# A hybrid recurrent decoder step: the rank projection on rows without the norm's root, rotary by copies, weights split early

## Chip, cores and metric

One core of a Trainium2 chip. The metric is the device time of one execution in microseconds; several executions are timed and their median is taken. Times from a trace are from one profiled execution of the kernel.

## What is computed

Two layers over 544 tokens: a prompt of 512, and eight sampled sequences of 4 tokens. The model width is 1024. All data is f32. Cut to what matters here:

```python
def _layer(x, pos, ...):
    h = _rmsnorm(x, norm_mix)                  # x * rsqrt(mean(x*x) + eps) * gain
    u = h @ w_in                               # one projection, its columns split:
    # u_a: 1536 columns r, k, v and 256 rank columns (wl, al, gl) of the RWKV-7 branch
    #      xm = u + mu * (u of the token before - u); then the recurrence
    # u_b: 2048 columns q, k, v, gate of the retention branch; q and k get rotary:
    qb, kb = _rope(qb, pos), _rope(kb, pos) * 128 ** -0.5
    # u_c: 2048 columns of the HGRN2 branch; u_g: 3072 columns, three merge gates
    p = einsum('btcw,cwd->btcd', stack(o_a, o_b, o_c), w_branch)
    x = x + sum(sigmoid(u_g) * p, branches) @ w_out
    gt, up = split(_rmsnorm(x, norm_ffn) @ w_ffn_in)
    return x + (silu(gt) * up) @ w_ffn_out

def _rope(x, pos):                             # halves of 64 of each head of 128
    return concatenate([x1 * cos - x2 * sin, x1 * sin + x2 * cos])
```

A final RMSNorm gives y. The states of the recurrences are outputs too.

## The kernel before

Channels lie on the 128 partitions and the 544 tokens on the free axis: `X` is 8 row tiles of 128 x 544. A PSUM tile (`P0`, `P1`, `Q0`, `Q1`) has two banks, 272 tokens in each. The f32 projections are made of fp32r products: a weight and a row are each split into a high part and the rest, and `three_products` (line 643 is its matmul) issues high x high, high x low and low x high, two matmuls of 272 columns each. So a *step* (one weight tile of 128 x 128 on one row tile) is 6 matmuls, and a projection to 128 columns is 8 steps.

The weights stream through a ring `W` of four slots, loaded by SP in the order of use (`load`). GpSimd splits each tile in two passes: the high part (line 501, `TENSOR_SCALAR`) and the low part (line 503, `TENSOR_TENSOR`). Inside the layers' first half the high part goes to one of four places of 512 columns in `WS`, and the low part to `WR`. In the merge, `out` and the two FFN projections a tile has one of three places `SW`: 0 is `WS`, 1 and 2 lie in the work area `BIG`. `SPLIT_TURNS` says which use takes which place; GpSimd waits on `split_used` of a place until TensorE has done with it. SP, GpSimd, TensorE, ScalarE and VectorE each run a program of their own in a fixed order, tied by semaphores.

A layer runs so:

- `norm1`. ScalarE squares the row tiles (line 1131), VectorE sums them (line 1475), TensorE multiplies the sum by a matrix of 1/128 (`norm`, line 693), ScalarE makes the root `RSTD` by Ln and Exp (lines 1136 and 1138), VectorE makes row tile x gain x root (line 1500), ScalarE rounds it to the high part `HH` (line 1158), and VectorE takes the difference as low part (line 1484).
- The rank projection `lora`: t0 and t1, 8 steps each. ScalarE spreads the results into `UP` (lines 1143 to 1145), VectorE mixes neighbouring tokens (lines 1514 to 1528, 1508, 1510), ScalarE applies Tanh and Sigmoid (`TW`, `TG`, line 1175). Then the first r, k, v tiles N0, N1, N2.
- Four stages, one for each 128 columns of the branches. TensorE's order in a stage: project B0; the rank products zw, za, zg; B1; the sum of squares `ss`, on which the key normalisation and the chunk decays hang (VectorE's line 1584 reads it); G0, B2, B3; then the many small jobs of the chunked recurrence, with *filler* steps of other projections (`fill`, tiles C0 to C3, G1.., N0 to N2 of the next stage) between them. In the small jobs lies the inversion by doubling: I1 to I4 and M1 to M4, where TensorE makes products, and ScalarE and VectorE take them from PSUM.
- Rotary of q (`UB[:, 0:TOK]`) and k: TensorE multiplies by a signed permutation `K["swap"]` (line 700, uses `B_ropeq` after M1 and `B_ropek` after M3), VectorE does u x cos, swapped x sin and the sum (`cosine`, `sine`, `rotated`).
- The gates' logits are stored to DRAM tile by tile (ScalarE, `gate`). In the merge, for each of 8 output tiles, three projections of 4 steps (b00, b01, b02, b10, b11, b12, four turns); SP loads the gate tiles back into `SG`; ScalarE takes the sigmoid; VectorE multiplies, adds to `M`, and makes its low part. `X` waits in DRAM during the stages and is loaded back by ScalarE's queue at the start of the merge.
- `out` (8 tiles), residual, `norm2` in the shadow of `ffn1` (44 tiles), and `ffn2`, the down projection, in two halves of 4 output tiles, 11 turns of two row tiles each. After half 0 VectorE clears the sum and adds the squares of row tiles 0 to 3; after half 1 those of 4 to 7. `norm1` of the next layer follows, and after the last layer the final norm and the output.

At the start SP loads x, the mean matrix, eps, `LPAR`, `PAR` and `SHINL`, waits for all, loads fourteen small constants, then the weights. GpSimd loads five large constants and two inputs.

## Time and profile before

| | |
|---|---|
| median of 3 runs | 2747.41 us (2746.34 to 2748.84) |
| the profiled execution | 2749.1 us |
| its span, first to last instruction | 2747.4 us |
| mean granted TensorE clock | 0.984 of full speed |
| TensorE matmul / weight load busy | 95% / 90% of the span |
| VectorE / ScalarE / GpSimd busy | 47% / 25% / 50% |

In the rows, PE is TensorE's matmuls, PEld its weight loads, DVE VectorE, ACT ScalarE, POOL GpSimd, SP SyncE; an engine's name with q is its instruction queue. A row in order of time gives the start (us from the span's start), the length of the merged piece, engine, line, operation, what it writes and reads, how many instructions are merged, and in brackets the idle time before it and what ended this. Matmuls overlap, so the length of a piece is a little more than the distance to the next.

### The profile page before, as it was taken

How to read it: one execution, taken by the hardware profiler on the slowest of the kernel's cores; microseconds unless marked ns; L12 is line 12 of the kernel's file. 1: busy time of each engine (PE TensorE's matmuls, PEld its weight loads, DVE VectorE, ACT ScalarE, POOL GpSimd, SP SyncE). 2: the span in 40 equal slices, each digit the busy share in tenths (PEclk: the TensorE clock that was granted, in tenths of full speed). 3: DMA queues.
4: the chain of work that ended last, by engine and by line, in shares of the span. 5: the costliest groups of instructions: out<-in, count | busy, mean ns of one | idle time of the engine just before them, and what ended most of it. 6: DMA issues, size and time to landing. Idle time of an engine off the chain costs nothing.

```text
span 2747.4 us, 66281 instructions
## 1 busy us (share of the span) xinstructions
PE 2619.6 (95%) x25812; PEld 2485.5 (90%) x25812; DVE 1283.0 (47%) x1830; ACT 685.2 (25%) x1196; POOL 1368.4 (50%) x1179
## 2 busy tenths in 40 slices
PE   5999999999999999999979999999999999999996
PEld 4989889899899999999978898998998999999996
DVE  4535535345246633336455353452463556333454
ACT  3322323223224211112132142231332322110122
POOL 4425446255255655556653461552553466555564
PEclk9999999999999999999989999999999999999998
DMA  4213122122126322212321221221221453222122
GB/s 172 66 41 103 55 68 95 34 88 76 37 92 210 116 85 84 91 58 81 100 89 51 76 90 33 88 78 37 93 66 54 145 164 100 92 84 87 59 84 81
DMA packets 84542, 233.61 MB, mean 85 GB/s; under 512 B 12176, under 2 KB 16288, under 8 KB 83312
## 3 DMA queue, kind: packets, MB, share of 16 engines
q1 hardware_dynamic: 66672, 188.40, 21.6%
q10 hardware_dynamic: 14112, 29.63, 2.8%
q0 software_dynamic: 3552, 12.56, 1.4%
q8 instruction: 164, 2.69, 0.4%
q14 instruction: 42, 0.34, 0.0%
HBM read 198.57 MB, written 31.98 MB: 84 GB/s over the span
## 4 chain that ended last, share of the span: by engine, by line
PE 79%; DVE 9%; PEld 4%; issue 3%; ACT 2%; DMA 2%; POOL 1%; SPq 0%; DVEq 0%; PEldq 0%; ACTq 0%; POOLq 0%
PE psP L643 43%; PE psQ L643 14%; PE psQ L707 10%; PEld psP L643 3%; PE psQ L700 3%; PE psQ L982 2%; PEld psQ L643 1%; PE psQ L955 1%; PE psP L972 1%; PE psP L707 1%; DMA W<-in_w_br 1%; PE psQ L947 1%; PE psP L966 1%; DVE BIG L1561 1%; DVE BIG L1510 1%
## 5 line engine op out<-in xcount | busy, mean ns | idle before, releaser
L501 POOL TENSOR_SCALAR WS<-W 128x512 fp32r<-128x512 f32 (+1 forms) x392 | 293.8, 749 | 842.9 <-PEq L637 446.9
L643 PE MATMUL psP<-HH,WS 128*128 128x272 f32 x2496 | 552.5, 307 | 28.1 <-DVE HL L1484 19.7
L643 PE MATMUL psP<-HH,WR 128*128 128x272 f32 x2240 | 470.0, 292 | 0.0
L643 PE MATMUL psP<-HL,WS 128*128 128x272 f32 x2240 | 469.9, 292 | 0.0
L643 PE MATMUL psP<-BIGR,WS 128*128 128x272 f32 x2976 | 425.4, 292 | 21.1 <-POOL WS L503 10.9
L643 PEld LDWEIGHTS psP<-HH,WS 128*128 128x128 f32 x2496 | 395.1, 192 | 51.7 <-issue 29.8
L643 PEld LDWEIGHTS psP<-BIGR,WS 128*128 128x128 f32 x2976 | 393.7, 190 | 29.8 <-issue 15.9
L503 POOL TENSOR_TENSOR WR<-W,WS 128x512 fp32r<-128x512 f32 x280 | 391.4, 1398 | 23.4
L643 PE MATMUL psQ<-BIGR 128*128 128x272 f32 x2848 | 388.7, 288 | 0.0
L643 PEld LDWEIGHTS psQ<-BIGR 128*128 128x128 f32 x2848 | 369.5, 188 | 0.2
L643 PEld LDWEIGHTS psP<-HL,WS 128*128 128x128 f32 x2240 | 359.3, 192 | 0.0
L643 PEld LDWEIGHTS psP<-HH,WR 128*128 128x128 f32 x2240 | 357.8, 193 | 0.0
L707 PE MATMUL psQ<-BIG 64*64 64x64 f32 (+1 forms) x5696 | 273.6, 232 | 28.8 <-DVE BIG L1657 8.0
L707 PEld LDWEIGHTS psQ<-BIG 64*64 64x64 f32 x5696 | 220.1, 134 | 76.1 <-issue 58.3
L503 POOL TENSOR_TENSOR BIGR<-W,BIGR 128x512 fp32r<-128x512 f32 (+1 forms) x128 | 233.2, 1822 | 10.7
L503 POOL TENSOR_TENSOR WS<-W,WS 128x512 fp32r<-128x512 f32 (+1 forms) x112 | 215.6, 1925 | 9.4
L501 POOL TENSOR_SCALAR BIGR<-W 128x512 fp32r<-128x512 f32 (+1 forms) x128 | 102.6, 801 | 184.4 <-PEq L637 152.1
L1484 DVE TENSOR_TENSOR UBR<-BIG,BIGR 128x544 fp32r<-128x544 f32 x88 | 127.5, 1453 | 135.7 <-ACT BIGR L1158 135.2
L643 PE MATMUL psP<-BIGR 128*128 128x272 f32 x864 | 142.9, 288 | 0.0
L1158 ACT ACTIVATE BIGR<-BIG 128x544 fp32r (+1 forms) x112 | 71.4, 656 | 219.1 <-PE psQ L643 215.4
L643 PEld LDWEIGHTS psP<-BIGR 128*128 128x128 f32 x864 | 122.0, 189 | 0.0
L1187 ACT ACTIVATE BIG<-psQ 128x64 f32<-128x64 f32 (+5 forms) x184 | 61.3, 333 | 241.9 <-PE psQ L707 232.9
(281 smaller groups left out, 3276.2 us busy)
## 6 DMA issues: line engine op xcount, KB each, us to landing
W<-in_w_stage SPq DMA_DIRECT2D x88, 512.0 KB, 3.7
W<-in_w_f SPq DMA_DIRECT2D x88, 512.0 KB, 3.7
W<-in_w_gate SPq DMA_DIRECT2D x48, 512.0 KB, 3.9
W<-in_w_f SPq DMA_DIRECT2D x88, 256.0 KB, 2.6
gates_waiting<-GB ACTq DMA_DIRECT2D x48, 272.0 KB, 4.3
BIG<-gates_waiting SPq DMA_DIRECT2D x48, 272.0 KB, 3.0
W<-in_w_br SPq DMA_DIRECT2D x48, 256.0 KB, 2.7
W<-in_w_out SPq DMA_DIRECT2D x16, 512.0 KB, 3.7
```

Of the source, the lines that this page charges most:

```text
L501: pool.tensor_scalar(high, src, 1.0, 0.0, ALU.mult, ALU.add).then_inc(high_part[q], 1)
L503: pool.tensor_tensor(low, src, high, ALU.subtract).then_inc(split[q], 1)
L643: mm = pe.matmul(out[:, a, 0:HT], a_, x_[:, a * HT:(a + 1) * HT], start=(first and n == 0), stop=(last and n == 2))
L700: mm = pe.matmul(b[:, a, 0:HT], weights, src[:, a * HT:(a + 1) * HT], start=True, stop=True)
L707: mm = pe.matmul(out[q], a[q], b[q], start=start, stop=stop, skip_group_check=True)
L947: mm = pe.matmul(b[:, 0, c * P:(c + 1) * P], KTK[n][:, c * P:(c + 1) * P], vt[:, c * P:(c + 1) * P], start=True, stop=True)
L955: mm = pe.matmul(b[:, a], KTK[n][0:DEC, SEQ:SEQ + P], VMB[n][0:DEC, a * 512:(a + 1) * 512], start=True, stop=True)
L966: pe.matmul(o, vt[:, c * P:(c + 1) * P], ATT[n][:, c * P:(c + 1) * P], start=True, stop=(c == 0))
L982: mm = pe.matmul(b[:, 0, c * P:(c + 1) * P], KS[:, c * P:(c + 1) * P], q[:, c * P:(c + 1) * P], start=True, stop=True)
L1158: act.activation(v, src, ACT.Copy).then_inc(rows_high, 1)
L1187: act.activation(dst, src, kw.pop("func", ACT.Copy), **kw).then_inc(emptyof(ph, use), 1)
L1484: tt(v, src, high, ALU.subtract).then_inc(rows_split, 1)
```

## The change

It has five parts.

1. **Rank projection.** t0 and t1 run on rows x times gain, without the root (`TH`, `TL`, which lie in `H2H` and `HL`). ScalarE makes the high part (`plain_rows`), VectorE the low part in one pass (`plain_low`). Row tiles 0 to 3 are made in the second half of the down projection of the layer before, a row in each of turns 1 to 4 there. TensorE does the first four steps of t0 and t1, then the last four of t0, then `norm`, then the rest of t1. VectorE multiplies the spread results by the root. N0 and N1 are projected together, step by step. ScalarE makes the rows' high parts (`high_h`) after it has spread the rank results.
2. **Rotary.** The two products with `swap` go away. ScalarE copies each half of q and k to the other half of `T[4]`, the sign moves into the sine table, and VectorE does the rest in two products and a sum, now around I4 and M4.
3. **Split places.** `SW[0]` and `SW[2]` change places: 0 lies in the work area, 2 is `WS`, and a new place 3 is the half of it. `out` takes 2 and 1, `ffn1` 2 and 1, `ffn2` 3 and 1. The waits ahead of the first splits change with them.
4. **Merge.** b00 is split without the waits for the last stage tiles; SP loads the weights of b01 and b02 before it waits for the end of the stage; the first six gate tiles are loaded by SP and all later ones by ScalarE, after each merged tile; `X` comes back before the last turn.
5. **Start.** `PAR` has a semaphore of its own, VectorE's preparation waits only for it, and the thirteen small constants are loaded from GpSimd's queue.

```diff
--- before.py
+++ after.py
...
-    ("out", KD // 2, [("t0", 0), ("t1", 1)]),
-    ("ffn1", FF_T // 2, [("g0", 0), ("u0", 1), ("g1", 0), ("u1", 1)]),
-    ("ffn2", FF_T, [("t0", 0), ("t1", 1)]),
+    ("out", KD // 2, [("t0", 2), ("t1", 1)]),
+    ("ffn1", FF_T // 2, [("g0", 2), ("u0", 1), ("g1", 2), ("u1", 1)]),
+    ("ffn2", FF_T, [("t0", 3), ("t1", 1)]),
...
+        SW = [None, (carve_split(1024), carve_split(1024)), tuple(blocks_of(WS, 2 * q) for q in range(2))]
+        SW[0] = carve_split(512), carve_split(512)
+        SW.append((WS[:, 1], WS[:, 3]))
+        TH, TL = H2H, HL
...
+            sp.dma_start(PAR[:], A["par"]).then_inc(par_loaded, 16)
+            for dst, n in ((X, "x"), (K["mean128"], "mean128"), (K["eps"], "eps"), (LPAR[:, 0:DEPTH], "lpar"), (SHINL, "shinl")):
...
-            for n in CONST_ORDER:
-                if n not in LARGE + ["mean128", "eps"]:
-                    sp.dma_start(K[n][:], A[n]).then_inc(loaded, 16)
...
+                for s, use in enumerate(MERGE):
+                    if s < 3:
+                        tile = tiles_of("last")[s - 3] + "b"
+                        sp.wait_ge(split_used[SPLIT_TURNS.place("last", tile)], SPLIT_TURNS.earlier(l, "last", 0, tile) + 2)
+                        sp.sem_inc(sp_go, 1)
+                    load(l, "merge", 0, use, A["w_br"][bass.ds(l * N_GATES + s, 1)], 512)
+                    if s == 3:
                         sp.wait_ge(act_done, l * 8 + 9)
                         sp.wait_ge(dve_done, l * 8 + 9)
                         sp.sem_inc(sp_go, 1)
-                        wait_emptied(sp, l, "merge", i - 1, use)
-                        sp.wait_ge(gate_stored, (l * N_GATES + i * 6 + s) * 16 + 32)
-                        sp.dma_start(SG[:, s], waiting).then_inc(gate_in[s], 16)
+                    for g in range(3 * s - 9, 3 * s - 6) if 3 <= s < 5 else ():
+                        sp.wait_ge(gate_stored, (l * N_GATES + g) * 16 + 32)
+                        sp.dma_start(SG[:, g], GD[g]).then_inc(gate_in[g], 16)
+                sp.sem_inc(sp_go, 1)
+                with sp.Fori(1, KD // 2) as i:
+                    for s, use in enumerate(MERGE):
+                        load(l, "merge", i, use, A["w_br"][bass.ds(l * N_GATES + i * 6 + s, 1)], 512)
...
+            for n in CONST_ORDER:
+                if n not in LARGE + ["mean128", "eps"]:
+                    pool.dma_start(K[n][:], A[n]).then_inc(loaded, 16)
...
+                for half in range(2):
+                    for use in ("t0", "t1"):
+                        split_half(l, "lora", 0, use, half)
+                for half in range(2):
+                    for use in NEXT[:2]:
+                        split_half(l, "first", 0, use, half)
+                split_halves(l, "first", 0, NEXT[2:])
...
-                pool.wait_ge(split_used[1], SPLIT_TURNS.earlier(l, "merge", 0, "b01") + 1)
-                pool.wait_ge(split_used[2], SPLIT_TURNS.earlier(l, "merge", 0, "b02") + 1)
-                pool.wait_ge(split_used[3], (l + 1) * SPLIT_TURNS.total[3] + 1)
...
+                pool.sem_inc(pool_go, 1)
+                split_weights("merge", 0, "b01", 512)
+                pool.wait_ge(split_used[3], SPLIT_TURNS.earlier(l, "ffn2", 0, "t0") + 1)
+                for use in MERGE[2:]:
...
+                pool.wait_ge(split_used[2], (l + 1) * SPLIT_TURNS.total[2] + 1)
...
+                for half in range(2):
+                    for t in range(2):
+                        if half and t:
+                            norm(l, "norm1", 2 * l)
+                        for k in range(4 * half, 4 * half + 4):
+                            if t == 0:
+                                pe.wait_ge(plain_split, l * KD + k + 1)
+                            project_step(l, "lora", 0, f"t{t}", k, TH, TL)
...
+                for k in range(KD):
+                    pe.wait_ge(rows_split, l * ROWS_N + ROWS["H1"] + k + 1)
+                    for t in range(2):
+                        project_step(l, "first", 0, f"N{t}", k)
+                project(l, "first", 0, "N2")
...
-                        if step == 1:
-                            wait_emptied(pe, l, ph, turn, "B0")
-                            square(l, ph, turn, "B_ropeq", K["swap"][:], UB[:, 0:TOK])
-                        else:
-                            wait_emptied(pe, l, ph, turn, "B1")
-                            square(l, ph, turn, "B_ropek", K["swap"][:], UB[:, TOK:2 * TOK])
...
+                act.activation(TH[:, k], X[:, k], ACT.Copy, scale=LP[:, k:k + 1]).then_inc(plain_high, 1)
...
+                for k in range(4, KD):
+                    act.wait_ge(x_ready, X_READY + l * 2 * KD + k - 7)
+                    plain_rows(k)
+                    square(2 * l, k, k % 2)
                 norm(l, "norm1")
...
-                high_h(l)
                 for t in range(2):
                     act.wait_ge(dve_done, l * 8 + 1)
                     spread(l, "lora", 0, t, f"t{t}")
+                high_h(l)
...
+                    def halves_swapped(n):
+                        u = (BQ, BK)[n]
+                        wait_emptied(act, l, ph, turn, f"B{n}")
+                        act.activation(T[4][0:HD], u[HD:P], ACT.Copy)
+                        act.activation(T[4][HD:P], u[0:HD], ACT.Copy).then_inc(S[f"B_c{n}"], 1)
+                    act.wait_ge(S["ar_r"], it1)
+                    halves_swapped(0)
...
+                            act.wait_ge(S["B_q"], it1)
+                            halves_swapped(1)
...
+                def merged(i, last):
...
+                        for s in () if last else range(3 * u, 3 * u + 3):
+                            act.dma_start(SG[:, s], GD[bass.ds((i + 1) * 6 + s, 1)].rearrange("a p n -> p (a n)")).then_inc(gate_in[s], 16)
+                act.wait_ge(gate_stored, (l + 1) * N_GATES * 16 + 16)
+                with act.Fori(0, KD // 2 - 1) as i:
+                    merged(i, False)
+                act.wait_ge(x_stored[0], l * 16 + 16)
+                act.wait_ge(x_stored[1], l * 16 + 16)
+                act.dma_start(X[:], XD).then_inc(x_back, 16)
+                merged(KD // 2 - 1, True)
...
+                act.wait_ge(lp_ready, l + 2)
+                for k in range(4):
+                    high_rows(1, k + 1)
+                    act.wait_ge(x_ready, X_READY + l * 2 * KD + KD + k + 1)
+                    plain_rows(k)
+                    square(2 * l + 2, k, k % 2)
+                with act.Fori(5, FF_T // 2) as i:
                     high_rows(1, i)
-                squares_of(1)
+            for k in range(4, KD):
...
+                stt(TL[:, k], X[:, k], LP[:, k:k + 1], TH[:, k], ALU.mult, ALU.subtract).then_inc(plain_split, 1)
...
+                for k in range(4, KD):
+                    plain_low(l, k)
+                    add_square(2 * l, k, k % 2)
...
+                    tt(UP[:, t, 1:1 + SEQ], UP[:, t, 1:1 + SEQ], RSTD[:, 0:SEQ], ALU.mult).then_inc(lr_scaled, 1)
+                    drawn = blocks(UP[:, t, 1 + SEQ:UPW], 5)[:, :, 1:5]
+                    tt(drawn, drawn, blocks(RSTD[:, SEQ:TOK], 4), ALU.mult).then_inc(lr_scaled, 1)
+                dve.wait_ge(lr_scaled, l * 4 + 4)
...
-                    def cosine(n):
+                    def turned(n):
+                        u = (BQ, BK)[n]
+                        w(S[f"B_c{n}"])
+                        tt(T[4], T[4], K["sin"][:], ALU.mult).then_inc(S["B_rot"], 1)
                         after(f"B{n}")
-                        tt(T[5], (BQ, BK)[n], K["cos"][:], ALU.mult).then_inc(S[f"B_c{n}"], 1)
-                    def sine(n):
-                        u, use = (BQ, BK)[n], ("B_ropeq", "B_ropek")[n]
-                        b = filled(use)
-                        w(S[f"B_c{n}"])
-                        emptied_by(use, tt(halves(u), halves(K["sin"][:]), pair(b), ALU.mult))
+                        tt(u, u, K["cos"][:], ALU.mult).then_inc(S["B_rot"], 1)
                     def rotated(n):
                         u = (BQ, BK)[n]
-                        after(("B_ropeq", "B_ropek")[n])
-                        tt(u, u, T[5], ALU.add).then_inc(S[("B_q", "B_k")[n]], 1)
+                        dve.wait_ge(S["B_rot"], it * 4 + 2 * n + 2)
+                        tt(u, u, T[4], ALU.add).then_inc(S[("B_q", "B_k")[n]], 1)
...
-                        if use == "M2":
-                            cosine(0)
-                            sine(0)
+                        if use == "I4":
+                            turned(0)
                         elif use == "M4":
-                            sine(1)
+                            turned(1)
...
-                        if use == "M2":
+                        if use == "I4":
                             rotated(0)
-                            cosine(1)
-                    rotated(1)
+                        elif use == "M4":
+                            rotated(1)
...
-                add_squares(0)
+                layer_params(l + 1)
+                for k in range(4):
+                    low_rows(1, k + 1)
+                    plain_low(l + 1, k)
+                    add_square(2 * l + 2, k, k % 2)
                 dve.sem_inc(dve_go, 1)
-                with dve.Fori(1, FF_T // 2) as i:
+                with dve.Fori(5, FF_T // 2) as i:
...
-    k["cos"], k["sin"] = (np.tile(g(ang), (2, 1)).astype(f) for g in (np.cos, np.sin))
+    k["cos"], k["sin"] = (np.concatenate((s * g(ang), g(ang))).astype(f) for g, s in ((np.cos, 1), (np.sin, -1)))
```

## Rows read from the trace of the kernel before

**Rows 1.** The head of the page: busy time, share of the span and instructions of each engine.

```profile
PE 2619.6 (95%) x25812; PEld 2485.5 (90%) x25812; DVE 1283.0 (47%) x1830; ACT 685.2 (25%) x1196; POOL 1368.4 (50%) x1179
```

**Rows 2.** TensorE's own waits over the whole span: what it waited for, total, times, longest.

```profile
PE psQ L693 <- DVE UC L1475: 33.4, 3, 21.7
...
PE psP L643 <- DVE UBR L1484: 5.1, 2, 3.3
```

**Rows 3.** The chain of waits: start, length, one full tile and two first stage tiles.

```profile
70.96 6.28 PE psP L643 x48
...
968.26 6.02 PE psQ L643 x48
...
1424.93 6.27 PE psP L643 x48
```

**Rows 4.** TensorE in order of time, around the norm of layer 1.

```profile
1379.59 2.18 PE L693 MATMUL psQ<-UC,c_mean 128*128 128x272 f32 x4 [7.03 <-DVE UC L1475]
...
1388.48 0.82 PE L643 MATMUL psP<-HH,WS 128*128 128x272 f32 x2 [6.71 <-DVE HL L1484]
```

**Rows 5.** GpSimd in order of time, at the kernel's start.

```profile
10.56 0.73 POOL L489 DMA_DIRECT2D c_cos<-in_cos  x1 [9.98 <-DMA SHINL<-in_shinl]
...
13.98 0.55 POOL L491 DMA_DIRECT2D GF<-in_gf  x1
...
25.06 0.61 POOL L501 TENSOR_SCALAR WS<-W 128x512 fp32r<-128x512 f32 x1 [10.53 <-DMA W<-in_w_lora]
...
25.76 1.26 POOL L503 TENSOR_TENSOR WR<-W,WS 128x512 fp32r<-128x512 f32 x1
```

**Rows 6.** VectorE in order of time: low parts in FFN and in the first norm, then the first stage.

```profile
1313.81 0.72 DVE L1484 TENSOR_TENSOR UBR<-BIG,BIGR 128x544 fp32r<-128x544 f32 x1 [6.07 <-ACT BIGR L1158]
...
1316.83 1.79 DVE L1484 TENSOR_TENSOR UBR<-BIG,BIGR 128x544 fp32r<-128x544 f32 x1 [2.29 <-ACT BIGR L1158]
...
1407.22 0.06 DVE L1514 MEMSET BIG<- 128x2 f32 x1 [8.07 <-ACT BIG L1145]
...
1425.37 0.06 DVE L1514 MEMSET BIG<- 128x3 f32 x1 [11.51 <-ACTq L1151]
...
1441.09 0.72 DVE L1584 TENSOR_SCALAR BIG<-psQ 128x544 f32<-128x544 f32 x1 [4.34 <-PE psQ L700]
```

**Rows 7.** ScalarE in order of time: the root of layer 1, and the rank branch's last gate.

```profile
1382.01 1.28 ACT L1136 ACT_TABLE_LOAD   x1 [4.54 <-issue]
...
1385.33 0.66 ACT L1138 ACTIVATE UB<-UB 128x544 f32<-128x544 f32 x1
...
1416.16 0.66 ACT L1175 ACTIVATE TG<-BIG 128x544 f32<-128x544 f32 x1
```

**Rows 8.** TensorE in order of time, around one rotary product.

```profile
142.33 1.19 PE L700 MATMUL psQ<-UB,c_swap 128*128 128x272 f32 x4
...
143.15 0.61 PE L643 MATMUL psP<-HH,WS 128*128 128x272 f32 x2
```

**Rows 9.** TensorE in order of time, first and fourth merge tile of each layer.

```profile
835.31 4.54 PE L643 MATMUL psP<-BIGR,WS 128*128 128x272 f32 x24 [2.58 <-POOL WS L503]
...
847.55 3.28 PE L643 MATMUL psP<-BIGR,WS 128*128 128x272 f32 x24 [1.70 <-POOL WS L503]
...
2187.67 3.28 PE L643 MATMUL psP<-BIGR,WS 128*128 128x272 f32 x24 [2.58 <-POOL WS L503]
...
2201.08 5.80 PE L643 MATMUL psP<-BIGR,WS 128*128 128x272 f32 x24 [4.02 <-POOL WS L503]
```

**Rows 10.** TensorE in order of time, the first step of the output projection of layer 0.

```profile
912.44 0.51 PE L643 MATMUL psP<-HH,WS 128*128 128x272 f32 x2 [1.35 <-POOL WS L503]
```

**Rows 11.** GpSimd in order of time, the output projection's first weights.

```profile
908.81 1.05 POOL L501 TENSOR_SCALAR WS<-W 128x1024 fp32r<-128x1024 f32 x1 [4.13 <-DMA W<-in_w_out]
...
909.94 2.37 POOL L503 TENSOR_TENSOR WS<-W,WS 128x1024 fp32r<-128x1024 f32 x1
```

**Rows 12.** The page's DMA issues: size of one, median time from issue to landing.

```profile
BIG<-gates_waiting SPq DMA_DIRECT2D x48, 272.0 KB, 3.0
```

More of the change, by code:

```diff
@@ L445, in _ @@
                 stage(STAGES - 1, True)
-                with sp.Fori(0, KD // 2) as i:
-                    for s, use in enumerate(MERGE):
-                        if s < 3:
-                            tile = tiles_of("last")[s - 3] + "b"
-                            sp.wait_ge(split_used[SPLIT_TURNS.place("last", tile)], SPLIT_TURNS.earlier(l, "last", 0, tile) + 2)
-                            sp.sem_inc(sp_go, 1)
-                        load(l, "merge", i, use, A["w_br"][bass.ds(l * N_GATES + i * 6 + s, 1)], 512)
-                        waiting = GD[bass.ds(i * 6 + s, 1)].rearrange("a p n -> p (a n)")
+                for s, use in enumerate(MERGE):
[5 more added lines that the diff above has]
+                    if s == 3:
                         sp.wait_ge(act_done, l * 8 + 9)
@@ L517, in _ @@
             with pool.Fori(0, DEPTH) as l:
-                for q in range(4):
-                    pool.wait_ge(split_used[q], l * SPLIT_TURNS.total[q] + 1)
-                split_halves(l, "lora", 0, ["t0", "t1"])
-                split_halves(l, "first", 0, NEXT)
+                for half in range(2):
[5 more added lines that the diff above has]
+                split_halves(l, "first", 0, NEXT[2:])
                 pool.wait_ge(loaded, 16 * N_SMALL)
@@ L663, in project_split, with project_step @@
                 unreleased.append((l, ph, i, use, split_used[q]))
-            def project_step(l, ph, i, use, k):
+            def project_step(l, ph, i, use, k, high=HH, low=HL1):
                 b = wait_free(pe, l, ph, i, use) if k == 0 else ps[PSUM_TURNS.place(ph, use)]
@@ L672, in project_step @@
                 w = (WS[:, q, (k % 4) * P:(k % 4 + 1) * P], WR[:, RING_TURNS.place(ph, use), k * P:(k + 1) * P])
-                mm = three_products(b, w, HH[:, k], HL1[:, k], k == 0, k == KD - 1)
+                mm = three_products(b, w, high[:, k], low[:, k], k == 0, k == KD - 1)
                 if k == 3:
@@ L679, in project_step, with project @@
                     unreleased.append((l, ph, i, use, split_used[q]))
[L681 removed]
+            def project(l, ph, i, use):
                 for k in range(KD):
[L684 to L685 removed]
                     project_step(l, ph, i, use, k)
@@ L710, in _ @@
             with pe.Fori(0, DEPTH) as l:
-                norm(l, "norm1", 2 * l)
-                for t in range(2):
-                    project(l, "lora", 0, f"t{t}", ready=None if t else l * ROWS_N + ROWS["H1"])
+                for half in range(2):
[6 more added lines that the diff above has]
+                            project_step(l, "lora", 0, f"t{t}", k, TH, TL)
                 pe.sem_inc(go, 1)
@@ L716, in _ @@
                 pe.wait_ge(large_loaded, 16 * N_LARGE)
-                for t in range(3):
-                    project(l, "first", 0, f"N{t}")
+                for k in range(KD):
[3 more added lines that the diff above has]
+                project(l, "first", 0, "N2")
                 release()
@@ L1151, in spread_done, with plain_rows @@
                 act.sem_inc(up_written, 1)
-            for k in range(KD):
+            def plain_rows(k):
+                act.activation(TH[:, k], X[:, k], ACT.Copy, scale=LP[:, k:k + 1]).then_inc(plain_high, 1)
+            act.wait_ge(lp_ready, 1)
+            for k in range(4):
+                plain_rows(k)
                 square(0, k, k % 2)
@@ L1405, in high_rows @@
                     for t in range(2):
-                        act.wait_ge(split_used[t], SPLIT_TURNS.earlier(l, "ffn2", half * (FF_T // 2) + i, f"t{t}") + 1)
+                        act.wait_ge(split_used[SPLIT_TURNS.place("ffn2", f"t{t}")], SPLIT_TURNS.earlier(l, "ffn2", half * (FF_T // 2) + i, f"t{t}") + 1)
                         high(FH[:, t:t + 1], FF[:, bass.ds(2 * i + t, 1)])
-                def squares_of(half):
-                    for k in range(4 * half, 4 * half + 4):
-                        act.wait_ge(x_ready, X_READY + l * 2 * KD + KD + k + 1)
-                        square(2 * l + 2, k, k % 2)
                 for t in range(2):
@@ L1450, in _ @@
             step(dve.memset(PARC[:], 0.0))
+            step(dve.memset(LPAR[:, DEPTH], 0.0))
             step(dve.memset(XM[:, 2, TOK:TOKP], 0.0))
@@ L1909, in add_outputs @@
                         add_to_x("ffn2", half, f"o{o}", 4 * half + o)
-                def add_squares(half):
-                    for k in range(4 * half, 4 * half + 4):
-                        add_square(2 * l + 2, k, k % 2)
                 dve.sem_inc(dve_go, 1)
```

56 lines of the change are left out of this document (27 added, 29 removed).

## Prediction

> **What bounds the kernel now.** I read the page first. TensorE is busy for 95% of the span and the other engines for about half of it or less [rows 1], so an edit counts only if it removes work from TensorE's queue or closes a gap in it. TensorE's waits come next [rows 2]. The largest group, 33.4 us in three pieces, is the sum-of-squares product `norm` waiting for VectorE: once at the start, once between the layers, once at the end. The refill of the low parts in the down projection costs 5.1 us in two pieces. Third, the chain of waits gives the pace and the landmarks: a full projection of eight row tiles takes 6.02 us, so 0.753 us a step, and the first stage projection B0 starts at 70.96 in layer 0 and at 1424.93 in layer 1 [rows 3]. Last, the order of time on each engine around every gap [rows 4 to 12].
>
> **The rotary products.** Two f32 products with the swap matrix leave each of the eight stages. One holds TensorE from 142.33 to 143.15, and the step behind it starts slowly, so 0.9 us each [rows 8], 16 x 0.9 = 14.4 us. What might keep them: TensorE passes them while ScalarE copies the third M group. Two filler steps (1.5 us) remain for that, and the copy is a third of that long, so I count the whole gain. If it did not hide, the lower bound is 0. The two half-height copies that replace a product cost ScalarE some 1.3 us each pair, in stretches in which it waits for TensorE, and VectorE keeps three passes for each rotation (two products, one sum). The first two now stand ahead of the I4 sums and can make these about 1 us late. TensorE has two filler steps there, too.
>
> **The boundary of layer 1.** TensorE ends the down projection at 1379.59 - 7.03 = 1372.56 [rows 4]. Up to B0 at 1424.93 lie 52.4 us, while the work is 16 rank steps and 24 first-tile steps, 40 x 0.753 = 30.1. So 22.3 are lost: 7.0 until the sum of squares is there, 2.2 in the cold product, 6.7 until the first low part [rows 4], and the rest in slow steps and low parts that come too late. After the change:
> - t0 and t1 on row tiles 0 to 3 need rows that were made during the down projection and weights in WS 0 and 2, which the down projection no longer uses: 8 steps, to 1378.6.
> - t0 on tiles 4 to 7 waits for one low part and one square sum a tile on VectorE, 0.72 us each alone and 1.79 beside a GpSimd split [rows 6], from about 1373.9. The last low part is there at about 1381.6, t0 ends at 1382.5, the product costs 1.1 (half of the cold 2.18), t1 ends at 1386.6.
> - The root took ScalarE from 1381.8 to 1385.99, with 1.28 for a table load that came after the wait [rows 7]. The squares now stand right ahead of it in the loop, so I put the load under the wait: 2.9 us, to 1386.5. Then ScalarE copies the two rank results (1.9 together) before the first high part, and low part 0 is there at about 1390.0. TensorE is idle for 3.4 us.
> - N0 and N1 go step by step together, 16 steps or 12.05 us, and VectorE's normalised row and low part are as long as the two steps. One more 1.3 for the clock (0 to 2.6, from the merge tiles below), then N2, 6.0. B0 starts at about 1410, 14.9 earlier.
>
> Behind it VectorE scales the rank rows (2 to 3.3 us), and shift, mix and gates take 9.6 us (1407.22 to 1416.82) [rows 6, 7], then ScalarE spreads N0 to N2. VectorE starts the stage at about 1417.8, 8 us behind B0 where it was 0.4 behind (1425.37). The next place where TensorE needs it is the product ss, and ahead of the pass that uses ss VectorE stood idle for 4.34 [rows 6], so 0 to 3.2 us are lost. I take 1. The term is 14, with bounds of 9 and 17.
>
> **The start.** SP gets rid of thirteen small loads, and they go into GpSimd's queue. GpSimd's seven issues took 10.56 to 14.53, 0.57 each [rows 5]. Twenty take 11.3 and end at 21.9. What is late next is the weight split that waits in the same queue. It started at 25.06, held by the load of its weights [rows 5], which now lands well before. The first split ends at about 24.2. From there 30.1 of steps, 2.5 of slow clock, 1.1 for the product, 3.4 idle and 1.3 of slow clock again give B0 at 62.6 instead of 70.96, less 1.3 at ss: 7 us. Bounds: 2, if each GpSimd issue is slower, and 9.
>
> **Down projection.** The squares of half 0 stood in front of the rows of turn 1. Now each pair of rows goes first: the 3.3 and the remainder of the 5.1 [rows 2] go away. VectorE gets four passes in a turn of 6.0 us for four turns, 2.9 us alone and at most 7.2 beside splits, so it could fall short by 1 us in a turn. I take 5, bounds 0 and 6.
>
> **Start of the merge.** TensorE ended the stage at 835.31 - 2.58 = 832.73 and began the fourth tile at 847.55, 14.8 us for three tiles of 3.0: 5.8 lost. In layer 1 it is 2185.09 to 2201.08, 6.9 lost, and the fourth tile itself took 5.80 instead of 3.2, 2.6 more [rows 9]. Now b00 is split early, b01 right after VectorE's and ScalarE's section ends, b02 stays behind the last filler tile, and the 2.2 MB of x no longer share the DMA engines with these loads. What ends last is then VectorE: eight low parts after G8, then the gating that frees the first bank, at about 11.2 us behind the end of the stage. That gives 3.6 and 4.8 + 2.6 = 7.4, together 11, with bounds of 5 and 15. Each gate tile is now reloaded by ScalarE after its merged tile, some 9 us ahead of its use.
>
> **Start of the output projection, a loss.** `out` t0 moves from split place 0 to 2, and place 2 is held by the last merge tile, which ends at 912.44 - 1.35 = 911.1 [rows 10]. The split of 1.05 + 2.37 [rows 11], which ran under that tile, now starts behind it: first step at 914.7 instead of 912.44. That is 2.3 a layer, and the gap of 3.6 us may cost clock. After a wait of 2.58 the 24 products took 4.54 in layer 0 and 3.28 in layer 1, after 4.02 they took 5.80 [rows 9], so 0 to 2.6 each, 0.7 taken. Together -6, bounds -4.6 and -10.
>
> On the clock the trace decides with these rows. The Trainium skill, "TensorE: Matmul & The Clock Gate", Part 1, says that the throttled state is the default and that activity releases it. By that, all four of the new gaps would end in a cold start, 4 x 2.6 instead of the 4.0 that I count for them, and the sum would be some 6 smaller.
>
> **The sum.** 14.4 + 14 + 7 + 5 + 11 - 6 = 45.4 us. The profiled execution took 2749.1 us with a span of 2747.4, so 1.7 lie outside. The median of the runs is 2747.41, and I take the gain off it: 2702.0 us. The end of the kernel (final norm, output) keeps its order and is counted at nothing.
>
> **Rivals.**
> - *The wait moves into the first stage.* The copies of the rank results ahead of the high parts and the scaling behind them make VectorE late by more than the slack at ss, at the bound of 3.2 or beyond. For it: VectorE starts the stage 8 us behind B0. Against it: TensorE needs only one short chain there. It takes 5 a layer: 2712. Chance 15%.
> - *VectorE and GpSimd exclude each other.* A low part takes 0.72 alone and 1.79 beside a split [rows 6]. All new low parts and sums fall where the splits run: some 3 us more at each start and 1 at each merge, together 8: 2710. Chance 12%. The Trainium skill, "SBUF — State Buffer", Who interferes with whom, says that a VectorE instruction with two SBUF inputs and a GpSimd instruction that reads SBUF hold each other up for a whole instruction. By that rule, the two rows agree with it.
> - *The rotary products don't come out of the time,* since TensorE then waits for ScalarE's M copies or the later I4 sums: without the 14.4, 2716. Against it: the filler steps. Chance 8%.
> - *Slower.* The gate tiles come back too late in the merge loop. Their reload is issued by ScalarE only after the merged sum, twelve reloads in both layers. Each has 9 us, and TensorE some 3 more before a bank is missing, while a landing took 3.0 in the median [rows 12]. Only from 12 us does it cost, and to eat 45 us each would have to be 16 us late: then the kernel is at 2750 or above. Chance 5%.
>
> **How the numbers follow.** The forecast holds 60%, with its own range of 2691 to 2714 from the bounds above, which hardly fall together. The rivals at 2710, 2712 and 2716 lie near it. The range reaches from 2690 to 2718 and leaves out about 2 in 10. A measurement of this kernel tells about 0.2% (5.5 us) from no change. Faster by more: 0.92, within it 0.03, slower 0.05.
>
> **What the changed profile would show.** No product with the swap matrix, and the filler step behind the M groups follows them at once. B0 near 62 and, in layer 1, 37.5 us after the last product of the down projection. In the merge the fourth tile 11 us after the last filler. Ahead of the first `out` step a wait of about 3.6 for GpSimd. No wait for UBR in turn 1 of the second half. The forecast is wrong if TensorE waits long for high parts behind the rank copies, if ss waits, or if GpSimd's twenty issues last beyond 24 us.

## The result, and the profile after

The changed kernel takes 2733.39 us in the median of six runs (2726.82 to 2737.29), the kernel before 2746.88 in its six runs beside them. The ratio is 0.9954, with a 95% interval of 0.9937 to 0.9971. By the ratio it is faster by 12.6 us (13.5 by the medians), where 45 were forecast, and the time lies above the stated range of 2690 to 2718. The profiled execution of the changed kernel is its fastest, 2726.82 us with a span of 2724.7. So the two profiles lie 22.7 us apart, 9 more than the medians.

TensorE stays the bound. The head of the page after, to set beside [rows 1]:

```profile
PE 2593.8 (95%) x25748; PEld 2466.7 (91%) x25748; DVE 1317.0 (48%) x1860; ACT 717.7 (26%) x1248; POOL 1381.9 (51%) x1192
```

TensorE's own waits after (us in total, times, longest):

```profile
PE psP L655 <- POOL WR L510: 28.8, 2, 24.3
PE psP L655 <- ACT BIG L1158: 15.5, 2, 7.8
PE psQ L717 <- DVE BIG L1749: 13.9, 32, 1.1
PE psP L655 <- POOL WS L510: 8.8, 4, 4.2
...
PE psP L655 <- DVE HL L1540: 6.3, 4, 2.5
...
PE psQ L703 <- DVE UC L1519: 4.9, 1, 4.9
```

The 33.4 us for the sum of squares [rows 2] are down to the last norm's 4.9, the waits for UBR are gone, and those for HL fell from 19.7 to 6.3. Three new ones stand in their place: 15.5 us for ScalarE in two pieces, a 1.1 us wait in each stage inside the group of 13.9, and two of 4.2 us for GpSimd's split. The 28.8 hold the start (24.3) and one of 4.5 at the head of layer 1.

TensorE in order of time around both starts: first rank step, first step of N0, N2, B0.

```profile
24.31 1.28 PE L655 MATMUL psP<-BIGR,WS 128*128 128x272 f32 x4 [24.31 <-POOL WR L510]
...
41.51 0.81 PE L655 MATMUL psP<-HH,WS 128*128 128x272 f32 x2 [2.53 <-DVE HL L1540]
...
63.95 0.81 PE L655 MATMUL psP<-HH,WS 128*128 128x272 f32 x2 [7.76 <-ACT BIG L1158]
...
72.87 0.51 PE L655 MATMUL psP<-HH,WS 128*128 128x272 f32 x2 [0.53 <-PE psP L655]
...
1364.31 1.27 PE L655 MATMUL psP<-BIGR,WS 128*128 128x272 f32 x4 [4.46 <-POOL WR L510]
...
1382.39 0.51 PE L655 MATMUL psP<-HH,WS 128*128 128x272 f32 x2 [2.52 <-DVE HL L1540]
...
1404.84 0.82 PE L655 MATMUL psP<-HH,WS 128*128 128x272 f32 x2 [7.76 <-ACT BIG L1158]
...
1414.02 0.51 PE L655 MATMUL psP<-HH,WS 128*128 128x272 f32 x2 [0.53 <-PE psP L655]
```

N2 is ready to run at 63.95 - 7.76 = 56.19, where the forecast had 62.6 - 6.0 = 56.6. Then it waits for ScalarE. What ScalarE does meanwhile, in order of time:

```profile
52.05 0.66 ACT L1177 ACTIVATE HH<-UB 128x544 fp32r<-128x544 f32 x1 [2.11 <-DVE UB L1556]
59.90 0.66 ACT L1196 ACTIVATE TW<-BIG 64x544 f32<-64x544 f32 x1 [7.18 <-DVE BIG L1566]
60.56 0.65 ACT L1197 ACTIVATE TW<-BIG 64x544 f32<-64x544 f32 x1
61.23 1.28 ACT L1198 ACT_TABLE_LOAD   x1
62.53 0.66 ACT L1198 ACTIVATE TG<-BIG 128x544 f32<-128x544 f32 x1
63.09 0.38 ACT L1156 ACTIVATE BIG<-psP 128x272 f32<-128x272 f32 x1
63.37 0.36 ACT L1157 ACTIVATE BIG<-psP 128x240 f32<-128x240 f32 x1
63.62 0.20 ACT L1158 ACTIVATE BIG<-psP 128x32 f32<-128x32 f32 x1
```

It stands idle for 7.18 us, because VectorE still scales, shifts and mixes the rank rows. Then come Tanh, Copy, a table load and Sigmoid, and only then the spread of N0 out of P0. N2 is to be written into P0. It starts as the spread ends, and its 48 products then take 8.41 us in the chain of waits, against 6.02 [rows 3]:

```profile
63.95 8.41 PE psP L655 x48
...
906.37 50.84 PE psP L655 x384
...
1404.84 8.66 PE psP L655 x48
...
2249.03 49.95 PE psP L655 x384
```

The merge does what was forecast, the output projection pays for it. TensorE at the fourth merge tile and the first step of `out`, in both layers:

```profile
838.84 1.41 PE L655 MATMUL psP<-BIGR 128*128 128x272 f32 x10
...
906.37 0.82 PE L655 MATMUL psP<-HH,WS 128*128 128x272 f32 x2 [4.23 <-POOL WS L510]
...
2181.49 6.17 PE L655 MATMUL psP<-BIGR 128*128 128x272 f32 x48
...
2249.03 0.51 PE L655 MATMUL psP<-HH,WS 128*128 128x272 f32 x2 [4.23 <-POOL WS L510]
```

The last filler tile ends at 827.44 and 2170.08, so the fourth tile starts 11.4 us behind it in both layers (14.8 and 16.0 before, [rows 9]). `out` waits 4.23 where it waited 1.35 [rows 10].

Between the same landmarks of the two profiles, after against before: start to B0 +1.9; down projection's end to B0 in layer 1 +1.8 (52.4 to 54.2); the eight stages -11.3; merge and `out` wait -5.4 (merge -11.0, wait +5.6); `out` and first FFN half +1.8; down projection -11.8; tail +0.3. The sum is -22.7.

Not all of the -11.3 of the stages is the change. The rotary products left with 14.4 us, and 6.8 of them came back as a wait (shown below), which leaves 7.6, or 3.8 a layer. Layer 0 gave 7.2 with the mean granted clock of its stages going from 0.99 to 1.00, layer 1 gave 4.1 with 0.99 in both profiles. So some 3.7 us in these two profiles are most likely a difference in clock and not in the kernels' work.

**The clock's share.** Half of a stretch at the lower of the two levels is lost, so an execution's time multiplied by its mean granted clock tells roughly what it would take at the full level. In the table below this is called the product. It has a flaw: a wait at the lower level counts only half in it. In the two waits of 7.76 us the granted clock was 0.65 and 0.68, so the product hides some 5 of their 15.5 us. The kernel before had a mean clock of 0.985 over 23 runs and a product of 2703.6 us in the median; the six runs after had 0.981 to 0.985, mean 0.983, and 2686.3. So by the product about 17 us are gone, and more time at the low level, idle or busy, took back 4 to 6. The kernel before alone had clocks from 0.980 to 0.990 over its 23 runs. The runs below are set out with both numbers: the six runs after differ by 10 us in time and by 2 in the product.

### The profile page after: what moved, and what is told of

Same layout as the page of the kernel before. It is cut to its first block, busy times and chain, and to the rows that moved or that the text cites. A ratio compares the mean times of both kernels' runs of the same rounds, so it can differ in the third digit from the quotient of the medians.

```text
span 2724.7 us, 66308 instructions
## 1 busy us (share of the span) xinstructions
PE 2593.8 (95%) x25748; PEld 2466.7 (91%) x25748; DVE 1317.0 (48%) x1860; ACT 717.7 (26%) x1248; POOL 1381.9 (51%) x1192
## 4 chain that ended last, share of the span: by engine, by line
PE 82%; DVE 9%; issue 4%; ACT 2%; POOL 1%; DVEq 0%; DMA 0%; SPq 0%; ACTq 0%; POOLq 0%; PEldq 0%
PE psP L655 45%; PE psQ L655 16%; PE psQ L717 10%; PE psQ L994 2%; PE psQ L710 2%; PE psQ L967 1%; PE psP L984 1%; PE psP L717 1%; DVE BIG L1566 1%; DVE BIG L1623 1%; PE psP L978 1%; PE psQ L959 1%; DVE BIG L1564 1%; PE psQ L917 1%; DVE BIG L1749 1%
## 5 line engine op out<-in xcount | busy, mean ns | idle before, releaser
L655 PE MATMUL psP<-HH,WS 128*128 128x272 f32 x2432 | 537.7, 307 | 36.5 <-ACT BIG L1158 15.5
L655 PE MATMUL psP<-HH,WR 128*128 128x272 f32 x2176 | 454.9, 291 | 0.0
L655 PE MATMUL psP<-HL,WS 128*128 128x272 f32 x2176 | 454.3, 290 | 0.0
L655 PE MATMUL psP<-BIGR,WS 128*128 128x272 f32 x2720 | 391.0, 291 | 33.9 <-POOL WR L510 28.8
L655 PEld LDWEIGHTS psP<-BIGR,WS 128*128 128x128 f32 x2720 | 360.1, 190 | 37.3 <-POOL WR L510 29.0
L655 PEld LDWEIGHTS psP<-HL,WS 128*128 128x128 f32 x2176 | 346.8, 191 | 0.0
L655 PE MATMUL psQ<-BIGR 128*128 128x272 f32 x2464 | 338.0, 288 | 0.0
L655 PEld LDWEIGHTS psQ<-BIGR 128*128 128x128 f32 x2464 | 320.2, 188 | 0.2
L717 PE MATMUL psQ<-BIG 64*64 64x64 f32 (+1 forms) x5696 | 273.7, 232 | 34.8 <-DVE BIG L1749 13.9
L655 PE MATMUL psP<-BIGR 128*128 128x272 f32 x1248 | 193.0, 290 | 1.1 <-DVE BIGR L1540 1.1
L655 PEld LDWEIGHTS psP<-BIGR 128*128 128x128 f32 x1248 | 169.2, 188 | 2.3 <-DVE BIGR L1540 1.6
```

Source lines behind the costliest of these rows:

```text
L655: mm = pe.matmul(out[:, a, 0:HT], a_, x_[:, a * HT:(a + 1) * HT], start=(first and n == 0), stop=(last and n == 2))
L717: mm = pe.matmul(out[q], a[q], b[q], start=start, stop=stop, skip_group_check=True)
```

## The experiments

All were timed in several rounds beside the kernel before.

| kernel | median us | ratio to before, interval | mean clock | product us |
|---|---|---|---|---|
| changed kernel | 2733.4 | 0.9954 (0.9937-0.9971) | 0.9830 | 2686.3 |
| n2_bank | 2717.9 | 0.9907 (0.9884-0.9931) | 0.9850 | 2677.9 |
| n2_bank_spread | 2713.6 | 0.9884 (0.9860-0.9907) | 0.9858 | 2674.9 |
| turned_late | 2729.4 | 0.9942 (0.9921-0.9962) | 0.9814 | 2678.8 |
| rotary_alone | 2733.1 | 0.9953 (0.9938-0.9967) | 0.9868 | 2697.6 |
| out_swap | 2737.0 | 0.9984 (0.9967-1.0002) | 0.9824 | 2688.9 |
| layers_unrolled | 2731.3 | 0.9955 (0.9938-0.9972) | 0.9852 | 2690.4 |
| three_fixes | 2707.5 | 0.9878 (0.9856-0.9900) | 0.9848 | 2666.4 |
| five_fixes | 2711.2 | 0.9892 (0.9870-0.9914) | 0.9863 | 2673.8 |
| places | 2728.3 | 0.9938 (0.9917-0.9960) | 0.9848 | 2686.7 |
| best | 2702.8 | 0.9848 (0.9824-0.9872) | 0.9874 | 2669.8 |

**n2_bank.** Does N2 wait for its bank?

```diff
-    ("first", 1, [("N0", "P0"), ("N1", "P1"), ("N2", "P0")]),
+    ("first", 1, [("N0", "P0"), ("N1", "P1"), ("N2", "Q1")]),
```

> The changed kernel with one edit: the third first-stage tile N2 goes to the PSUM bank Q1 instead of P0, which N0 still holds. Theory A (the bank is what the rank part of the change runs into): the two waits of 7.76 us for ScalarE ahead of N2 are gone and N2 takes 6.0 instead of 8.4 us. What is left of the wait moves to B0, which needs N1's bank, spread about 1.6 us after N0's: some 2 to 4 us. B0 of layer 0 starts at 65 to 67 instead of 72.87, and the kernel gains 6 to 8 us a layer, 12 to 16 together, over the changed kernel: ratio to the kernel before about 0.990. Rival B (the chain of VectorE and ScalarE behind the norm is the bound in any case): B0 moves forward, but the stage waits as much longer at its first products with T or TW, and the gain over the changed kernel is under 4 us: ratio 0.994 to 0.996.

Theory A holds: 15.5 us less in the medians, some 13 by the two ratios, which compare each kernel with the kernel before in its own rounds. The product falls by 8.4 only, since the lost waits stood partly at the low level. TensorE at B0 of layer 0:

```profile
65.00 0.51 PE L655 MATMUL psP<-HH,WS 128*128 128x272 f32 x2 [2.28 <-ACT BIG L1158]
```

N2 follows N0 and N1 with no gap, B0 comes 7.9 us earlier, and the first products of TW move forward by 6.3 (78.98 to 72.64). So the first stage takes back 1.6 of the 7.9 and leaves the rest.

**n2_bank_spread.** The rest of that wait:

```diff
                 act.wait_ge(lr_mix, l * 2 + 2)
+                for t in range(2):
+                    spread(l, "first", 0, t, f"N{t}")
                 act.activation(TW[0:64], XM[0:64, 0, 0:TOK], ACT.Tanh)
...
-                for t in range(3):
-                    spread(l, "first", 0, t, f"N{t}")
+                spread(l, "first", 0, 2, "N2")
```

> As n2_bank, and ScalarE spreads N0 and N1 ahead of the Tanh, Copy and Sigmoid of the rank rows instead of behind them. Theory A: the rest of the wait, now at B0, shrinks by these three passes (some 2.5 to 3.3 us), B0 of layer 0 starts at 62 to 64, and the gain over n2_bank is 2 to 3 us a layer, unless the products of TW, which now come later, make TensorE wait: then half of it. Rival B: no gain over n2_bank.

TensorE at B0 of layer 0 and at the first rank step of layer 1:

```profile
63.66 0.51 PE L655 MATMUL psP<-HH,WS 128*128 128x272 f32 x2 [0.53 <-PE psQ L655]
...
1361.10 1.27 PE L655 MATMUL psP<-BIGR,WS 128*128 128x272 f32 x4 [5.98 <-issue]
```

The wait at B0 is gone, and the gain is 4.4 us in the medians and 3.0 in the product, against 4 to 6 expected. The runs of the two kernels overlap (2716.5 to 2721.5 and 2710.1 to 2718.2). The second row shows something else: TensorE stands idle for 5.98 us and waits for nothing that the profile shows, while GpSimd's low part was ready at 1358.30.

**turned_late.** VectorE's first rotation behind the I4 sums:

```diff
-                        if use == "I4":
-                            turned(0)
-                        elif use == "M4":
+                        if use == "M4":
                             turned(1)
...
                         if use == "I4":
+                            turned(0)
                             rotated(0)
```

> The changed kernel with one edit: VectorE's first rotation (two products and the sum) stands behind the three I4 sums and not ahead of and around them. Theory A (two passes of 0.7 and 1.1 us ahead of the I4 sums make TensorE wait 1.07 us in every stage): that wait is gone, each stage is 0.8 to 1.1 us shorter (187.2 to about 186.2 in the mean), 6 to 9 us in all: ratio to before 0.992 to 0.993. Rival B (the wait only moves to the M2 sums or to a later place, since VectorE has the same work to do): 0 to 2 us, ratio 0.995.

In the changed kernel VectorE stands like this between the I3 sums (L1749 up to 137.57) and the I4 sums (L1749 at 140.27):

```profile
138.59 0.72 DVE L1694 TENSOR_TENSOR BIG<-BIG,c_sin 128x544 f32<-128x544 f32 x1
139.22 1.13 DVE L1696 TENSOR_TENSOR UB<-UB,c_cos 128x544 f32<-128x544 f32 x1
140.27 0.61 DVE L1749 TENSOR_TENSOR BIG<-BIG,psQ 128x192 f32<-128x192 f32 x2
```

TensorE's next products wait for these sums:

```profile
140.76 0.45 PE L717 MATMUL psQ<-BIG 64*64 64x64 f32 x8 [1.07 <-DVE BIG L1749]
```

With the edit the same group of waits reads:

```profile
PE psQ L717 <- DVE BIG L1747: 7.1, 32, 0.3
```

13.9 to 7.1 us is 0.85 a stage, and the product falls by 7.5 us, inside theory A's 6 to 9. The time fell by 4.0 only, and this kernel's clock was the lowest of all (0.9814). The gain is shown on the wait and the product, and not on the time alone.

**rotary_alone.** The kernel before with the rotary part only (`B_ropeq` and `B_ropek` out, `halves_swapped`, `turned` and `rotated` in as the change has them).

> The kernel before with the rotary part of the change alone: no products with the swap matrix, two half-height copies on ScalarE, VectorE's rotation where the change puts it. Theory A (what the profile of the changed kernel shows: 0.9 us leave TensorE for each product, and 1.07 us come back as a wait per stage): 8 x (1.8 - 1.1), 5 to 7 us: ratio about 0.998. Rival B (nothing is given back by the rotary part itself, the wait comes from another part): 14 us, ratio 0.995. Rival C (the products don't come out of the time at all): ratio 1.000.

The waits are those of theory A: the group of the sums stands at

```profile
PE psQ L707 <- DVE BIG L1692: 14.0, 32, 1.1
```

and the product is 6.0 to 8.0 us below the kernel before (2703.6 and 2705.6 in the 23 and the first 17 of its runs). The time fell by 14.3 us, as in rival B, with a higher clock (0.9868, the kernel before 0.9852 in the same rounds). Why the clock was higher is open. The rotary part alone is as fast as the whole change (0.9953 and 0.9954). The other parts take 11 us off the product and come with a clock lower by 0.0038, which is 10 us.

**out_swap.** The output projection's split places:

```diff
-    ("out", KD // 2, [("t0", 2), ("t1", 1)]),
+    ("out", KD // 2, [("t0", 1), ("t1", 2)]),
```

> The changed kernel with one edit: the output projection's tile t0 is split into place 1 and t1 into place 2 (it was 2 and 1). Place 1 is left by the merge tile before the last, so the first weights of the output projection can be split under the last merge tile. Theory A (the early merge split was paid for by the output projection, which waits 4.23 us for GpSimd's low part where it waited 1.35 before): the wait falls to about 1 us in both layers and the cold steps behind it go, 3 to 5 us a layer, 6 to 10 together over the changed kernel: ratio to before 0.992 to 0.993. Rival B (the split now has to wait at the FFN, whose first tile g0 takes the place 2 that the last output tile leaves late, or the load of t0's weights lands too late): under 3 us, ratio 0.995, with a new wait at the first FFN tile.

Rival B. TensorE at the first steps of `out` and of the FFN:

```profile
904.81 0.52 PE L655 MATMUL psP<-HH,BIGR 128*128 128x272 f32 x2 [1.99 <-POOL BIGR L510]
...
958.96 1.27 PE L655 MATMUL psP<-BIGR,WS 128*128 128x272 f32 x4 [4.23 <-POOL WS L510]
```

The wait of 4.23 moves to whichever tile takes the place that the tile ahead of it still reads. The kernel is no faster for it, but slower by 3.6 us in the medians and 2.6 in the product.

**layers_unrolled.** What are the 4.46 and 5.98 us ahead of layer 1's first rank step?

```diff
-            with pe.Fori(0, DEPTH) as l:
+            for l in range(DEPTH):
```

(and the same for `pool`, `act` and `dve`).

> The changed kernel with the loop over the two layers written out twice on TensorE, GpSimd, ScalarE and VectorE, with no other edit. Theory A (the 4.46 us that TensorE waits ahead of the first rank step of layer 1, and the 6.1 us that GpSimd stands idle ahead of its split, are the jump back to the loop's head, whose instructions have to be fetched again): the gap between the down projection's last product and the first rank step falls from 4.46 to under 2 us, and B0 of layer 1 comes 2 to 4 us earlier after the down projection's end (53.8 now): ratio to before 0.994. Rival B (the gap is the landing of the rank weights, which share the DMA engines with the store of x): the gap stays at 4 to 5 us and the time too, ratio 0.995.

The cause of the gap is theory A's. The first rank step follows the down projection after 0.56 us:

```profile
1362.85 0.73 PE L655 MATMUL psP<-BIGR,WS 128*128 128x272 f32 x4 [0.56 <-PE psQ L655]
```

In the changed kernel both engines jump there. GpSimd stood idle for 6.10 us with no releaser and made its low part late, which is the 4.46 of TensorE. In n2_bank_spread GpSimd was ready, and TensorE's own 5.98 showed. In the changed kernel the DMA queues from 1355 to 1364 carried instructions, in layers_unrolled from 1354 to 1364 none:

```profile
q14 instruction: 5, 0.04, 1.3%
q8 instruction: 1, 0.02, 0.7%
```

The Trainium skill, "Runtime: NRT & Kernel Launch", Instruction fetch mechanics, says that a taken branch to a target outside the loaded pages stalls its engine until that page is fetched. The trace agrees, with 4.4 to 6.2 us on TensorE in the runs that keep the loop.

But the kernel is no faster (0.9955). B0 of layer 1 starts 48.3 us behind the down projection where it was 54.2 (the expectation has 53.8), and of these 5.9 us the profile gives back 5.5: 1.5 up to B0 of layer 0, 0.5 in its stages, 0.5 from there to the end of the down projection, 1.3 in the stages of layer 1 and 1.7 behind them. The largest single pieces are two waits in the merges that show no releaser, where the changed kernel waited 0.7 each:

```profile
PE psQ L655 <- issue: 4.4, 2, 2.2
```

One reading has to be kept out. Written out, the profile puts 19.2 us of TensorE's waits among the stages' small products down to nothing:

```profile
PE psQ L717 <- issue: 19.2, 60, 1.0
```

These are not new waits. They stand in place of groups that the changed kernel has under VectorE's name, the 13.9 us of L1749 above and

```profile
PE psQ L717 <- DVE BIG L1769: 2.0, 8, 0.2
```

which with 1.8 for nothing shown make 17.7. The wait ahead of the I4 sums is one of them, 1.02 us here in layer 0 and 1.07 there. Nor does the written out kernel fetch more. Over the whole execution its two instruction queues carried 158 and 31 packets, those of the changed kernel 164 and 44. What the small losses are is open.

**three_fixes, five_fixes.** The first three edits together; then with out_swap and layers_unrolled.

> The changed kernel with N2 in bank Q1, the spreads of N0 and N1 ahead of the Tanh, and the first rotation behind the I4 sums. Theory A (each of the three waits is a loss of its own): the gains add up, 2675 less 7 to 8 us at a full clock, ratio to before about 0.986. Rival B (they share a cause, or the clock takes the gain back): no faster than n2_bank_spread, 0.988.

> As three_fixes, with out_swap and layers_unrolled too. Theory A: all edits add up, 6 to 10 us for the output projection and 2 to 6 us for the jump (more than in layers_unrolled alone, since the waits behind it are gone): ratio to before 0.980 to 0.983. Rival B: no faster than three_fixes.

The three add up: 25.9 us below the changed kernel, and the product is 8.5 below n2_bank_spread. The last two add nothing: 3.7 us more together in the medians, 7.4 in the product. In five_fixes B0 of layer 1 starts 39.0 us behind the down projection (1393.44 - 1354.4); the forecast was 37.5, and in three_fixes it was 44.3. What is won there is lost elsewhere, as in the two runs above.

**places, best.** Places for all later tiles, such that no tile takes the place that the tile just ahead still reads:

```diff
-    ("out", KD // 2, [("t0", 2), ("t1", 1)]),
-    ("ffn1", FF_T // 2, [("g0", 2), ("u0", 1), ("g1", 2), ("u1", 1)]),
-    ("ffn2", FF_T, [("t0", 3), ("t1", 1)]),
+    ("out", KD // 2, [("t0", 1), ("t1", 2)]),
+    ("ffn1", FF_T // 2, [("g0", 1), ("u0", 2), ("g1", 1), ("u1", 2)]),
+    ("ffn2", FF_T, [("t0", 1), ("t1", 3)]),
...
+                split_weights("ffn2", 0, "t0", 512)
                 pool.wait_ge(split_used[2], (l + 1) * SPLIT_TURNS.total[2] + 1)
                 pool.sem_inc(pool_go, 1)
+                split_weights("ffn2", 0, "t1", 512)
```

(the loop of the down projection's splits then begins at 1, and GpSimd waits for place 3 ahead of the second halves of the rank weights).

> The changed kernel with the places of the split weights dealt anew: the output projection 1 and 2, FFN tiles g 1 and u 2, down projection t0 1 and t1 3, and the first down tile split ahead of the wait for place 2. Theory A (a tile must never take the place that the tile just ahead of it on TensorE still reads): the 4.23 us ahead of the output projection fall to about 2, as in out_swap, and the new 4.23 us at the first FFN tile do not come: 2 to 4 us a layer at a full clock, ratio to before 0.993 to 0.994. Rival B (GpSimd has no time left there, so the wait only moves on, to the first down tile): ratio 0.995 to 0.998.

> three_fixes and places together. Theory A: 2707.5 less 4 to 8, ratio to before 0.984 to 0.986. Rival B: no faster than three_fixes, 0.987 to 0.988.

places: 5.1 us less in time, nothing in the product, so by itself unclear; the 4.23 is down to 2.24, and no new wait stands at the FFN. The tile behind it took 48.41 us in both layers, nearly the 48.14 and 48.19 of the kernel before. best adds the three fixes and is the fastest kernel of this study, 2702.8 us, 0.9848 (0.9824 to 0.9872). Its product is 3.4 above that of three_fixes and its clock higher, so whether places helps of itself stays open. What is left of best's waits for GpSimd and for the jump:

```profile
PE psP L660 <- POOL BIGR L510: 5.3, 4, 2.7
PE psP L660 <- issue: 5.1, 1, 5.1
```

## Why the prediction was wrong

The direction was right and the size was not. In the profiles 22.7 us came where 45.4 were summed, in the medians 13.5.

- **The step that failed: "N0 and N1 go step by step together ... then N2, 6.0. B0 starts at about 1410."** In layer 0 N2 was ready within 0.4 us of the forecast, partly by luck: the rank steps and the idle time behind them were 1.7 us shorter than forecast, N0 and N1 1.3 longer. The next sentence of the prediction even says that ScalarE spreads N0 to N2 only behind shift, mix and gates. It does not ask who waits for that spread. N2 goes into P0, which N0 holds until then. Cost: 7.76 and 2.4 (8.41 for 6.02) in layer 0, 7.76 and 2.6 in layer 1, 20.5 us together. n2_bank took the wait away and gave 15.5, n2_bank_spread 19.8.
- **The boundary of layer 1 was mis-sized a second time.** "8 steps, to 1378.6" lets the rank steps follow the down projection at once. TensorE waited 4.46, for GpSimd that came late from its own jump, and in n2_bank_spread, where GpSimd was ready, 5.98 for TensorE's jump. Before, by the order of the program, the jump fell into the wait of 7.03 [rows 4]. N2 was ready 37.2 us behind the down projection, against 31.5. Both starts together: +3.7 us measured, -21 forecast. The miss of 24.7 is more than the whole shortfall of 22.7 between forecast and profiles; the misses of the other terms nearly cancel.
- **The rotary products.** They left, 0.9 us each. "The first two now stand ahead of the I4 sums and can make these about 1 us late. TensorE has two filler steps there, too": the sums were that late, and the two steps don't cover it. 0.85 a stage came back, 6.8 of the 14.4 us. The net 7.6 was inside the bounds, and the reason given for the whole gain was wrong.
- **The merge**: 11.0, forecast 11, with the fourth tile at 11.4 instead of 11.2. The reloads by ScalarE (3.8 us to landing in the median, 3.0 in [rows 12]) made nobody wait.
- **`out`**: the wait grew by 2.9 and 2.7, forecast 2.3 each, and the tile behind it by 2.7 and 1.8, forecast 0.7 each. Together 10.1, forecast 6, just beyond the bound of 10. The first FFN half then took 1.3 us less in each layer, which was not forecast and was not separated.
- **Down projection**: 11.8 instead of 5. The 3.34 and 1.71 of [rows 2] are gone, and with them the slow steps behind them. But the last turns of each second half are also shorter, 6.09 us instead of 6.30, and each first half by 0.8 to 0.9. Why was not separated.
- **The clock**: the sum counted 4.0 us for the slow steps behind four new gaps, ahead of the first step of N0 and ahead of `out` in each layer. All four ended in such steps. Behind the 2.53 and 2.52 the granted clock was 0.57 and 0.56 for some 4 us, behind the two 4.23 it was 0.56 and 0.69 for 6.1 and 5.5. In layer 1 the first row of `out` still ran in 0.51 and the slow ones came right behind it. The tile took 50.84 and 49.95 where one took 48.14 and 48.19 before, and the slow start of N0 and N1 cost some 1.6 in each layer (an estimate: the first twelve steps took 10.8, at 0.753 each they take 9.2 with the overlap of the last). That is 7.7 together. The Trainium skill, "TensorE: Matmul & The Clock Gate", Part 1, says that the throttled state is the default and that activity releases it. The trace agrees at all four gaps and at N2 in both layers, at 1.6 to 2.7 us each.
- **The rivals**: none is what happened. The wait moved, but to N2, ahead of the first stage; `ss` did not wait: from B0 to the first long group of the small products both kernels took 44.8 us, where the forecast counted 1 us lost in each layer. VectorE passes of 1.13 and 1.79 us beside splits are there, and no wait of TensorE at the rank steps came from them.

## What to carry to other kernels

When a chain of other engines is taken off TensorE's path, list for each buffer that the freed work writes who holds it and until when: the copy out of a PSUM bank may still stand at the end of the old chain. When a wait is removed, look at what it covered; here it was a jump of 4 to 6 us. When a wait loses its releaser in a profile, look at the same place in the other profile before calling it new. And judge an edit of under 0.5% by its own wait in the trace and by time and granted clock together, since kernels that differ by one or a few edits drew mean clocks from 0.981 to 0.987, and single runs of one kernel from 0.980 to 0.990.

## What the runs showed of the hardware

- A loop over a long body costs at its jump: 4.4 to 6.2 us on TensorE here, with instructions on the DMA queues. Written out, the gap is 0.56, and the kernel is no faster; where the time goes was only located.
- The mean granted clock differs by run and by kernel, enough to hide a difference: rotary_alone (0.986 to 0.989 over 11 runs) and the changed kernel (0.981 to 0.985 over 6) are equal in time and 11 us apart in the product.
- The clock can fall during a wait or just behind it: after the same wait of 4.23 us the first row took 0.82 us in one layer and 0.51 in the other, and both tiles went on in slow rows.
